# The state space stage of a hybrid decoder kernel, rebuilt: first chunks summed in PSUM, exponents from bf16 parts, the gate's product on GpSimd

**Profiler page.** The page is one execution under the profiler, slowest core; times in us unless marked ns, Lnnn a source line. Parts: engine busy times, 40 slices in busy tenths (PEclk is TensorE's granted clock), DMA queues, the critical chain, the costliest instruction groups (busy, mean ns, idle before and its releaser), DMA issues.

```text
span 4286.3 us, 55244 instructions; the slowest of 8 cores (4259.8 to 4286.3 us)
## 1 busy us (share of the span) xinstructions
PE 3271.3 (76%) x19062; PEld 1658.4 (39%) x19062; DVE 2068.7 (48%) x2179; ACT 1388.2 (32%) x2050; POOL 911.4 (21%) x791
## 2 busy tenths in 40 slices
PE   3497999999624544444379997979999587569999
PEld 2343444444311221121156663434444255234444
DVE  3643445555667777777246662224432144411122
ACT  2522555555322222222146662311112112221111
POOL 2531000000002333334000002521115321641113
PEclk7598999999856566666655557999999799779999
DMA  7474334434212212121674425468633731246422
GB/s 198 139 231 110 89 97 117 102 89 134 99 61 70 62 47 70 47 70 29 163 207 144 143 89 157 138 103 148 119 95 108 154 99 36 94 84 75 44 68 104
DMA packets 431038, 453.97 MB, mean 106 GB/s; under 512 B 246472, under 2 KB 361040, under 8 KB 424112
## 3 DMA queue, kind: packets, MB, share of 16 engines
q1 hardware_dynamic: 280304, 351.23, 26.0%
q0 software_dynamic: 138160, 85.10, 14.1%
q10 hardware_dynamic: 12304, 14.12, 1.1%
HBM read 376.04 MB, written 142.59 MB: 121 GB/s over the span
## 4 chain that ended last, share of the span: by engine, by line
PE 58%; DVE 15%; issue 10%; DMA 8%; ACT 5%; POOL 2%; ACTq 1%; SPq 1%; DVEq 1%; POOLq 0%
PE pf2a_u L1428 7%; PE pgu_u L699 7%; PE pgu_u L545 7%; PE pgu_u L540 7%; PE pf2d_u L1446 6%; PE pf_u L2393 4%; DMA mw_u<-ada_w 3%; DVE Mt_u L1811 3%; PE pf2d_u L1441 2%; DVE H_u L1829 2%; PE pcv_u L899 2%; PE pfc_u L860 1%; PE p_o_u L2166 1%; PE p_s_u L2129 1%; DVE H_u L1834 1%
## 5 line engine op out<-in xcount | busy, mean ns | idle before, releaser
L1428 PE MATMUL pf2a_u<-hT_u,Wc_u 128*128 128x512 bf16 x1536 | 365.3, 381 | 17.0 <-DMA Wc_u<-hy_w_in 17.0
L540 PE MATMUL pgu_u<-hTn_u,Wgu_u 128*128 128x512 bf16 (+1 forms) x1584 | 343.2, 359 | 20.0 <-DMA Wgu_u<-ffn_w_up 20.0
L545 PE MATMUL pgu_u<-hTn_u,Wgu_u 128*128 128x512 bf16 (+1 forms) x1584 | 341.3, 357 | 8.5 <-DVE hid_u L594 8.5
L1555 DVE SCALAR_TENSOR_TENSOR acc_u<-raw_u,cw_u,acc_u 128x2048 f32<-128x2048 f32 x144 | 338.6, 2351 | 15.0
L1860 POOL TENSOR_TENSOR Dm_u<-tri_s_u,dtAall_u 128x512 f32<-128x512 f32 x136 | 199.7, 1473 | 618.3 <-PE p_seg_u L1689 613.5
L699 PE MATMUL pgu_u<-Wd_u,hid_u 128*128 128x512 bf16 (+1 forms) x1452 | 319.7, 382 | 0.9 <-DVE hid_u L594 0.9
L1446 PE MATMUL pf2d_u<-hT_u,Wq_u 128*128 128x512 bf16 (+1 forms) x1472 | 305.9, 354 | 4.3 <-DMA Wq_u<-hy_w_in 4.3
L1689 PE MATMUL p_seg_u<-Dm_u,ustr_s_u 128*128 128x512 f32 x272 | 230.6, 957 | 96.7 <-ACT Lt_u L1753 82.7
L2262 DVE TENSOR_TENSOR Pbl_u<-Ptl_u,Eh_u 128x1024 bf16<-128x1024 f32 (+1 forms) x208 | 231.8, 1139 | 106.3 <-ACT Ptl_u L2204 98.8
L594 DVE TENSOR_TENSOR hid_u<-sgl_u,pgu_u 128x512 bf16<-128x512 f32 (+1 forms) x198 | 123.6, 630 | 325.1 <-PE pgu_u L545 307.4
L563 ACT ACTIVATE sgl_u<-pgu_u 128x512 f32<-128x512 f32 (+1 forms) x198 | 109.4, 553 | 522.1 <-PE pgu_u L540 485.1
(11 more groups left out here) (272 smaller groups left out, 5621.6 us busy)
## 6 DMA issues: line engine op xcount, KB each, us to landing
xt_u<-xe SPq DMA_DIRECT2D x48, 512.0 KB, 4.2
X<-xt_u SPq DMA_DIRECT2D x48, 512.0 KB, 2.6
mw_u<-ada_w SPq DMA_DIRECT2D x48, 512.0 KB, 5.3
XSB<-stg_u SPq DMA_DIRECT2D x80, 256.0 KB, 3.3
xsb_u<-XSB SPq DMA_DIRECT2D x32, 640.0 KB, 6.0
ZS<-zst_u SPq DMA_DIRECT2D x17, 1024.0 KB, 6.4
ztl_u<-ZS SPq DMA_DIRECT2D x17, 1024.0 KB, 6.9
mw_u<-ada_w POOLq DMA_DIRECT2D x32, 512.0 KB, 6.2
```

The source lines that it names most:

```text
L540: m = pe.matmul(pgu[2 * (a % 3)][:, 0:n], Wgu[ft % RW][:, 0, k, :], hT[:, k, c0:c0 + n], start=(k == 0), stop=(k == 7))
L545: m = pe.matmul(pgu[2 * (a % 3) + 1][:, 0:n], Wgu[ft % RW][:, 1, k, :], hT[:, k, c0:c0 + n], start=(k == 0), stop=(k == 7))
L1428: m = pe.matmul(pf[r % 3], Wc[cbk % 2][:, k, ci * 128:(ci + 1) * 128], hT[:, k, tt * 512:(tt + 1) * 512], start=(k == 0), stop=(k == 7))
L1555: dve.scalar_tensor_tensor(acc[hv], rw[:, kk + o:kk + o + 2048], cw[:, ct * 4 + kk:ct * 4 + kk + 1], acc[hv], ALU.mult, ALU.add).then_inc( ...
```

**Old kernel.**

| | us |
|---|---|
| time before, median of 2 | 4294.72 |
| the profiled execution, its own time | 4287.9 |
| its span on the slowest core | 4286.3 |
| VectorE busy, whole span | 2068.7 |
| ScalarE busy | 1388.2 |
| TensorE busy | 3271.3 |
| GpSimd busy | 911.4 |

**Task.**

```python
a_cs = jnp.cumsum(dt * A.astype(f32).reshape(g, r), axis=2)          # per chunk of 128 tokens
xdt = x * dt[..., None]
seg = a_cs[:, :, :, None] - a_cs[:, :, None, :]
decay = jnp.exp(jnp.where(causal, seg, -jnp.inf))
cb = jnp.einsum('bclgn,bcsgn->bclsg', Cm, Bm)
y_diag = jnp.einsum('bclsgr,bcsgrp->bclgrp', cb[..., None] * decay, xdt)
decay_end = jnp.exp(a_cs[:, :, -1:] - a_cs)
states = jnp.einsum('bcsgn,bcsgrp->bcgrpn', Bm, xdt * decay_end[..., None])
chunk_decay = jnp.exp(a_cs[:, :, -1])
def step(hs, inp):
    st, dec = inp
    return dec[..., None, None] * hs + st, hs
...
y_off = jnp.einsum('bclgn,bcgrpn->bclgrp', Cm, prev) * jnp.exp(a_cs)[..., None]
# and in the caller
y = y + d_skip.astype(jnp.float32)[:, None] * xs.astype(jnp.float32)
y = rms_norm(y * jax.nn.silu(z), ssm_norm_g)
```

**Modification.** In the stage `ssd` alone:

- The 15 first chunks get a part of their own, closed by one more barrier. A chain of additions on VectorE gives each chunk its decay up to the end of chunk 14, which goes into the weight of each token; so the four products of 15 chunks are summed in four banks of PSUM, and H is copied out once.
- In the same part the sums of dt*A of all 17 later chunks are taken at once, and with log(dt) they are split into three bf16 parts (high, middle, low), transposed, in `acs3` and `lda3`. In the masks six bf16 matmuls (with -1e30 above the diagonal, and selections of heads `hsel`) give seg + log(dt) instead of one float32 matmul (seen in the trace as two pieces) over GpSimd's product. dt thereby moves out of `xdt`, which is gone, and the masking out of the product with C.B.
- The scaling of y_off by exp(a_cs) moves from VectorE (one operation per group) to ScalarE (eight per group, of 64 columns).
- The product with silu(z) moves from VectorE to GpSimd; `junk2` becomes bf16; y's PSUM tile is doubled; the gate's work is spread over four steps of the next chunk.

```diff
+    hs = np.zeros((128, 32, 128), np.float32)
+    for h in range(32):
+        hs[[h, 64 + h, 96 + h], h, :] = 1.0
+    c["hsel"] = hs.reshape(128, 4096)
+    c["negm"] = np.tile(np.where(k[:, None] > k[None, :], np.float32(-1e30), np.float32(0.0)), (1, 4)).astype(np.float32)
...
+                        def sums(c0, n):
+                            pe.matmul(p_a[:, 0:32 * n], tri, flat(dtAall[:, c0:c0 + n, :]))
+                            pe.matmul(p_b[:, 0:32 * n], ones, flat(dtAall[:, c0:c0 + n, :])).then_inc(*sum_mm.up())
+
+                        def turn(i):
+                            j0, n = turns[i]
+                            if i == 0:
+                                pe.wait_ge(*rep_d.at(3))
+                            else:
+                                pe.wait_ge(*hi_d.at(2 * i))
+                                pe.wait_ge(*r1_d.at(2 * i))
+                            for q in range(n):
+                                m = pe.matmul(p_x[0][:, q * 128:(q + 1) * 128], pos4[:, j0 + q].rearrange("p r h -> p (r h)"), tri)
+                            m.then_inc(*x_mm.up())
+                            for q in range(n):
+                                pe.matmul(p_x[1][:, q * 128:(q + 1) * 128], lnd4[:, j0 + q].rearrange("p r h -> p (r h)"), identf, start=True, stop=False)
+                                m = pe.matmul(p_x[1][:, q * 128:(q + 1) * 128], neg4[:, j0 + q].rearrange("p r h -> p (r h)"), tri, start=False, stop=True)
+                            m.then_inc(*x_mm.up())
+
+                        sums(0, OT0)
+                        for c in range(OT0):
+                            pe.wait_ge(*xw_d.at(c + 1))
+                            for g in range(4):
+                                m = pe.matmul(p_h[g], xsb[c % 4][:, 2048 + g * 128:2048 + (g + 1) * 128], xw[c % 2][:, g * 512:(g + 1) * 512],
+                                              start=(c == 0), stop=(c == OT0 - 1))
+                            m.then_inc(*st_mm.up())
+                            if c == 0:
+                                sums(*parts[0])
+                            if c == 2:
+                                pe.wait_ge(*acs_d.at(1))
+                                pe.wait_ge(*dnd_d.at(1))
+                                pe.wait_ge(*dnd_e.at(3))
+                                sums(*parts[1])
+                            if c + 1 in turn_after:
+                                turn(turn_after[c + 1])
...
+                        def split(i):
+                            j0, n = turns[i]
+                            cols, w = slice(j0 * 128, (j0 + n) * 128), n * 128
+                            for x, dst in enumerate((acs3, lda3)):
+                                act.wait_ge(*x_mm.at(2 * i + x + 1))
+                                act.copy(dst[:, cols], p_x[x][:, 0:w]).then_inc(*hi_d.up())
+                            for x, dst in enumerate((acs3, lda3)):
+                                act.wait_ge(*r1_d.at(2 * i + x + 1))
+                                act.copy(dst[64:128, cols], rest[x][64:128, 0:w]).then_inc(*mid_d.up())
+                            for x, dst in enumerate((acs3, lda3)):
+                                act.wait_ge(*r2_d.at(2 * i + x + 1))
+                                act.copy(dst[96:128, cols], rest[x][96:128, 0:w]).then_inc(*lo_d.up())
+
+                        act.wait_ge(*sum_mm.at(1))
+                        act.copy(flat(tot), p_b[:, 0:32 * OT0]).then_inc(*tot_d.up())
+                        act.wait_ge(*dndf_d.at(1))
+                        act.activation(flat(wgtf), flat(wgtf), AF.Exp).then_inc(*dndf_e.up())
+                        act.wait_ge(*lnd_m.at(1))
+                        act.activation(flat(lnd), flat(lnd), AF.Ln).then_inc(*lnd_d.up())
+                        for c in range(OT0):
+                            if c in own_after:
+                                own_part(own_after[c])
+                            if c in turn_after:
+                                split(turn_after[c])
+                        act.wait_ge(*st_mm.at(OT0))
+                        for g in range(4):
+                            act.copy(H[:, g * 512:(g + 1) * 512], p_h[g]).then_inc(*h_out.up())
+                            act.copy(Hb[:, g * 512:(g + 1) * 512], p_h[g]).then_inc(*h_out.up())
...
+                        dve.wait_ge(*tot_d.at(1))
+                        for c in range(OT0 - 2, -1, -1):
+                            if c < OT0 - 2:
+                                dve.wait_ge(*chain.now())
+                            dve.tensor_tensor(tot[:, c, :], tot[:, c, :], tot[:, c + 1, :], ALU.add).then_inc(*chain.up())
+                        dve.wait_ge(*chain.now())
+                        dve.tensor_tensor(flat(wgtf), flat(tot), p_a[:, 0:32 * OT0], ALU.subtract).then_inc(*dndf_d.up())
+                        dve.tensor_scalar(lnd, dtall[:, OT0:32, :], 1e-37, 1.0, ALU.max, ALU.mult).then_inc(*lnd_m.up())
+                        dve.wait_ge(*dndf_e.at(1))
+                        dve.tensor_tensor(wgtf, wgtf, dtall[:, 0:OT0, :], ALU.mult).then_inc(*wgtf_d.up())
+                        dve.wait_ge(*wgtf_d.at(1))
...
+                        def rest_1(i):
+                            j0, n = turns[i]
+                            cols, w = slice(j0 * 128, (j0 + n) * 128), n * 128
+                            for x, dst in enumerate((acs3, lda3)):
+                                dve.wait_ge(*hi_d.at(2 * i + x + 1))
+                                if i >= 1:
+                                    dve.wait_ge(*lo_d.at(2 * (i - 1) + x + 1))
+                                dve.tensor_tensor(rest[x][64:128, 0:w], p_x[x][64:128, 0:w], dst[64:128, cols], ALU.subtract).then_inc(*r1_d.up())
+
+                        def rest_2(i):
+                            j0, n = turns[i]
+                            cols, w = slice(j0 * 128, (j0 + n) * 128), n * 128
+                            for x, dst in enumerate((acs3, lda3)):
+                                dve.wait_ge(*mid_d.at(2 * i + x + 1))
+                                dve.tensor_tensor(rest[x][96:128, 0:w], rest[x][96:128, 0:w], dst[96:128, cols], ALU.subtract).then_inc(*r2_d.up())
+
+                        for c in range(OT0):
+                            dve.wait_ge(*xs_ld[c % 4].at(c // 4 + 1))
+                            if c >= 2:
+                                dve.wait_ge(*st_mm.at(c - 1))
+                            dve.tensor_tensor(xw[c % 2].rearrange("p (h d) -> p h d", h=32), xsb[c % 4][:, 0:2048].rearrange("p (h d) -> p h d", h=32),
+                                              BL(wgtf[:, c, :], 2, [128, 32, 64]), ALU.mult).then_inc(*xw_d.up())
+                            if c in own_after:
+                                own_part(own_after[c])
+                            if c - 1 in own_after:
+                                own_weight(own_after[c - 1])
+                            if c in turn_after:
+                                rest_1(turn_after[c])
+                            if c - 1 in turn_after:
+                                rest_2(turn_after[c - 1])
+
+                    stage_end()
...
+                    yield "open", 0, 0
+                    for j in range(NOT):
+                        yield "mask", j, 0
+                        yield "mask", j, 1
+                        for u in range(8):
+                            if u + 2 < 8:
+                                yield "mask", j, u + 2
+                            yield "y", j, u
+                            if u == 3 and j + 1 < NOT:
+                                yield "open", j + 1, 0
+                            if j >= 1 and u in (0, 2, 4, 6):
+                                yield ("gate", "var", "norm", "turn")[u // 2], j - 1, 0
+                        if j < NOT - 1:
+                            yield "state", j, 0
+                    for what in ("gate", "var", "norm", "turn"):
+                        yield what, NOT - 1, 0
 
...
                         if what == "mask":
                             n = j * 8 + u
-                            pe.wait_ge(*dm_d.at(n + 1))
                             if n >= 2:
                                 pe.wait_ge(*lt_d.at(n - 1))
-                            pe.matmul(p_seg[n % 2], ustr, Dm_l[n % 2].rearrange("p h l -> p (h l)")).then_inc(*seg_mm.up())
+                            seg, tok = p_seg[n % 2], slice(j * 128, (j + 1) * 128)
+                            pe.matmul(seg, identb, neg, start=True, stop=False)
+                            pe.matmul(seg, lda3[:, tok], hsel[:, u * 512:(u + 1) * 512], start=False, stop=False)
+                            for hh in range(4):
+                                h = u * 4 + hh
+                                m = pe.matmul(seg[:, hh * 128:(hh + 1) * 128], hsel[:, h * 128:(h + 1) * 128], acs3[:, tok], start=False, stop=(hh == 3))
+                            m.then_inc(*seg_mm.up())
                         if what == "y":
```

(138 more changed lines are left out.)

196 lines of the change are left out of this document (75 added, 121 removed).

**After the run.** Change in run time: -3.8%.

The changed kernel takes 0.9617 of the time before (95% interval 0.9597 to 0.9637), 3.8% less; its comparable runs lie at 4124.4 to 4145.6 us, six of the seven below 4131.5. In some executions of any of these kernels the cores of one die, or of both, run at a lower granted clock and take longer, so times are compared only between executions without this, or by the die that was free of it.

The account below looks back on a forecast made before the run. In the stage, VectorE and the waits passing between it, ScalarE and TensorE were taken to bound the kernel. 4294.7 - 50 (first part) - 107 (output chunks) = 4138 us, range 4065 to 4205 us.

Parts of the forecast that it names:

- The stage runs alone between barriers, so its saving comes off the end in full: State space model stage: it runs alone between two barriers, so whatever it saves shortens the kernel by the full amount.
- First part at 112 us, 50 saved: The 15 chunks that only build the state: 162 us before, 112 us after summing in PSUM, 50 us saved.
- The idea (no decay, no addition, no wait for H): First 15 chunks: summing in PSUM leaves per chunk one VectorE product (2.3 us) and four matmuls.
- fifteen chunks of 10.7 us: First part before the change: 10.7 us from one decay of H to the next, 162 us in all.
- the float32 matmuls behind the exponents: First part: an added TensorE cost, with a 512-column piece taking 975 ns.
- the state's matmuls, put at 0.6 us each: First part: four matmuls of some 0.6 us remain per chunk.
- A chunk of 37.5 us, 107 us saved: The 17 output chunks: 43.8 us each before, 37.5 after, about 6.3 us gained per chunk, 107 us in all.
- the 1 us forecast: Output chunks: VectorE product Mt, 1486 ns on average beside GpSimd's eight products per chunk, should take under 1 us without them.
- the 32 small evictions: Output chunks: ScalarE gets 32 evictions of 64 columns per chunk, costing about 7 us.
- GpSimd's product by silu(z): Output chunks: the gate's product goes to GpSimd and needs about 4.1 us; ScalarE waits in its order for it.
- 6.3 us of the 15 were to reach the chunk: Output chunks: of 15 us taken off VectorE per chunk, only about 6.3 us shorten the chunk.
- The other side: Output chunks: ScalarE's evictions and GpSimd wait line up, 47 us per chunk, kernel 4350 us; no separate chance given.

**Why the prediction was right, and where its steps were off.**

**The outcome.** 4138 us were predicted (4065 to 4205), 4124 to 4146 measured. The gain has two causes. The first is the first part: the recurrence over the first 15 chunks is replaced by a sum in PSUM. With that alone in the kernel before, it took 4176.9 to 4184.0 us against 4283.6 to 4289.5, about 105 us less, and the stage's time to the first mask product Mt (exponential times C.B) fell from 175.5 to 66.0 us, by 109 us. In the changed kernel the preparation of the exponents takes 25 of these back. The second cause is that GpSimd's mask product is gone: with that product alone taken out of the kernel before (which leaves the exponents out as a computation, while everything else runs), an output chunk took 38.7 us instead of 44.1, 92 us over 17 chunks. All that was rebuilt in those chunks brings 80 us together (39.3 us a chunk), so the other moves in them cost 12 us on balance, if the parts simply add up: 109 - 25 + 92 - 12 is 164 us.

**How near the total came is in part luck.** The prediction's 157 us were 50 for the first part and 107 for the output chunks; 85 and 80 were measured. The first error is 35 us too little, the second 27 us too much, and they cancelled.

**The stage runs alone between barriers, so its saving comes off the end in full: right.** The stage gained 165 us on the slowest cores, the kernel 164 us by the ratio of times, and the medians of the two dies' spans fell by 164 and 169 us. (The slowest cores of the two profiled executions differ by 156 us only, because one of them was 11 us slower behind the stage.)

**First part at 112 us, 50 saved: the wrong size.** It took 90.9 us and saved 85. The idea (no decay, no addition, no wait for H) was right. Two terms were mis-sized. The part before was counted as fifteen chunks of 10.7 us (161 us; the prediction has 162), where the stretch from the stage's first work to the first Mt took 175.5. And 112 us for the part after were too many; the prediction does not divide them, but it names the float32 matmuls behind the exponents first, by a 512-column piece of 975 ns. These have 128 columns and took 303 to 370 ns, 22 us in all, and the state's matmuls, put at 0.6 us each, took 0.45, 19.3 us for 15 chunks. TensorE as a whole was not the limit: it waited 34.1 us for VectorE's product of x with the token weights. VectorE's order set the pace, with 4.2 us per chunk, of which 2.4 are the product. Preparing the exponents cost 25 us (90.9 us with it, 66.0 us without): in VectorE's order the subtractions behind the bf16 parts took 12.2 us and the waits for ScalarE about as much. ScalarE in its turn waited 13.6 us for the float32 matmuls, so they have a part in the 25 us that was not separated.

**A chunk of 37.5 us, 107 us saved: too much by 27 us.** It took 39.3 us. The cause named for the gain was right: Mt fell from 1486 to 752 ns on average, below the 1 us forecast, and in the run without GpSimd's mask products to 687 ns. The costs named were nearly right one by one: the 32 small evictions took 7.0 us per chunk (7 forecast), GpSimd's product by silu(z) 4.49 us (4.1 forecast). ScalarE did stand 8.0 us per chunk waiting for that product, with VectorE idle for 7.6 us of it; but it had stood 8.9 us at the same place in the kernel before, waiting for VectorE. The term that was mis-sized is what work taken off VectorE is worth: 6.3 us of the 15 were to reach the chunk, and 4.7 did. (The 15 us themselves were well sized: about 9 of moved work, and Mt down to about 0.7 us.)

**What the 15 us taken off VectorE bought.** VectorE's busy time per chunk did fall by about 15 us, from 34.6 to 19.8 (518.8 us in 15 chunks before, 296.3 after). But 6.8 of these were waiting that the trace shows as busy: in the run without GpSimd's mask products it fell to 27.8 us with no work moved, and the chunk by 5.4 us. The other 8 us, with all that came with moving them, brought nothing on balance. The runs on single moves show:

- The scaling on ScalarE costs time. With it put back on VectorE, the chunk takes 38.25 us: eight evictions take 1.74 us per group in ScalarE's order, one VectorE operation 0.7.
- The product by silu(z) on GpSimd gains or loses by what it is held against. Put back on VectorE it met GpSimd's skip product and took 5.74 us instead of 2.29, and a chunk 40.5 us instead of 39.3. Kept apart from the skip product as well, it took 2.29 us and a chunk 37.3, so against that order the move to GpSimd costs 2.1 us per chunk.
- Moving ScalarE's square for the norm two masks later shortened the chunk to 36.8 us (34 had been expected). In its trace Mt then runs beside GpSimd's product and takes up to 4.4 us, 1268 ns on average; that this is what kept the chunk from 34 us was not tested by itself.

**The other side**, that ScalarE's small evictions and its wait for GpSimd line up and a chunk takes 47 us, did not come. Both costs exist, but the first is 1.1 us per chunk (39.3 against 38.25 with the scaling on VectorE) and the second 2.1 (39.3 against 37.3).

How the six bf16 matmuls of a mask compare with the two float32 pieces by themselves was not isolated; the changed kernel's rows show about 0.55 us each for the two of 512 columns and 0.28 for the four of 128. Nor were the removal of the xdt product, the copy of C.B on ScalarE, the doubled PSUM tile of y and the spread gate. And the run without GpSimd's mask products also freed TensorE from waiting for them (0.9 us per chunk before), so its 5.4 us are not GpSimd's hold on VectorE alone.

**What to carry to other kernels.**

Where GpSimd works beside VectorE, look first at the spread of VectorE's durations (here 674 to 4103 ns for one operation): time lost there looks like busy time, and here taking away GpSimd's mask products (5.4 us per chunk), or starting its skip product after another event (3.3 us, with the product by silu(z) on VectorE), was worth more than moving 8 us of work off VectorE. When work leaves a busy engine, ask what stands behind it in the order of the engine that gets it: here the next masks stood in ScalarE's order behind a wait of 8 us. A linear recurrence whose intermediate states nobody reads can be summed in PSUM with the decays in the weights: 109 us here.

**What the runs showed of the hardware.**

- VectorE and GpSimd did not share, they took turns: 5.74 us for a product of 2.29 us that started beside one of 3.62 us on GpSimd, nearly the sum of 5.91; a mask product of 0.69 us took 4.39 us and ended 0.5 us after GpSimd's. A VectorE addition with one input in PSUM kept its 0.68 us beside the same GpSimd product. The Trainium skill, page "SBUF — State Buffer", section "SBUF: two separate sides", says that the two engines lock a shared port pair for a whole instruction, against VectorE operations with two SBUF inputs when GpSimd reads SBUF, and that the one that starts second fully blocks. The trace agrees with this, by the numbers just given.
- The delay is not always VectorE's: with GpSimd's mask products gone in the kernel before, its skip product began beside VectorE's product by silu(z) and took 5535 ns on average, while VectorE's took 2554. Which of the two began first decided, by as little as 0.03 us: at 1363.13 us VectorE's began, GpSimd's 0.03 us after it, and they took 2.29 and 5.74 us; at 1553.66 us GpSimd's began, VectorE's 0.34 us after it, and they took 3.62 and 5.43 us. Both engines show the wait as busy time:

```profile
L1866 POOL TENSOR_TENSOR tmp_u<-xsb_u,dsk_b_u 128x2048 f32<-128x2048 bf16 x12 | 66.4, 5535 | 395.5 <-DVE yacc_u L1839 395.5
...
L1842 DVE TENSOR_TENSOR yacc_u<-yacc_u,ztl_u 128x2048 f32<-128x2048 f32 x12 | 30.6, 2554 | 2.4 <-DVE yacc_u L1839 2.4
```
